# A hybrid decoder trunk on one core: three of four couples of the down projection by seven products

## The chip, the cores and the metric

The kernel runs on one core of one Trainium2 chip. The metric is the device time of that core in microseconds (us), as the median of several runs; lower is better. The engines are TensorE (PE; its weight loads are listed as PEld), VectorE (DVE), ScalarE (ACT), GpSimd (POOL) and SyncE (SP), which here only issues loads.

## The reference, cut to what matters

Two layers run over 576 rows at once (512 prompt rows and 64 sample rows), D = 1024, d_ff = 4096. What the change touches is the end of a layer:

```python
hdn = jnp.square(jax.nn.relu(x @ w_up))
x = layer_norm(DEEPNORM_ALPHA * x + hdn @ w_down, ln2_g, ln2_b)
```

Everything before it in a layer (the input projection, gated convolution, retention, memory attention, the merge) is untouched.

## The kernel before, in words

**Precision.** Every projection is computed with about fp32 precision from three fp32r matmuls: a weight is split into a high part (a rounded copy, `w_hi`) and a low part (the rest, `w_lo`), the rows likewise (`x_hi`, `x_lo` for the layer's x, `b_hi`, `b_lo` for the hidden rows), and hi*hi + hi*lo + lo*hi is accumulated in PSUM. Rows lie along the free axis: 576 columns in two halves of 288 (`COLS[0]`, `COLS[1]`), because a PSUM bank holds 512.

**Stages.** The feed-forward part of a layer runs in four groups g = 0..3 of 1024 hidden columns. A group is an up projection of eight tiles of 128 hidden columns, and a down projection of eight tiles of 128 output columns over those 1024 hidden ones, added into `r`. Two tiles that share one half of the raw weight buffer `stage` are a couple; SyncE loads a couple (1 MB) when the couple before it in that half has been split (`split_done`).

**A plain tile** (`product`) is 8 k-blocks x 3 terms x 2 halves = 48 matmuls of 288 columns. GpSimd makes its high part (one `tensor_scalar`, 1024 elements) and its low part (four `tensor_tensor` of 256) in `split_four`; VectorE adds the result to `r` in `down`, which frees the two PSUM banks (`pair_free`).

**A couple by seven products** (`seven_products`) is one step of the Strassen-Winograd scheme on a 2 x 2 grid: two halves of k, two tiles, two halves of the rows. It takes seven products of 4 k-blocks x 3 terms = 12 matmuls, 84 in all, where two plain tiles take 96. For it one needs four sums of row quarters (`s_raw`, split into `s_hi`, `s_lo`), four sums of weight quarters (`weight_sum`, kept in the PSUM tensor `qb`), high and low parts of three raw quarters (`seven_high` on ScalarE, `raw_low` on GpSimd) and of the four weight sums (`seven_high`, `sum_low` on VectorE), and the results put together (`keep_part` on ScalarE, `quarter_out` on VectorE). Before the change only the up projections of groups 1 to 3 use it; their row sums are those of x and are made once a layer, in group 0.

**The order on each engine is written out by hand**, and each engine works strictly in it, waiting on semaphores. During the seven products of a couple the other engines prepare the next one. After product j, `prod_done` rises, and slot j of the weight buffers may be overwritten. Hidden values leave a couple through `squared` (VectorE), `hidden_high` (ScalarE) and `hidden_low` (GpSimd; for the last couple of a group VectorE, L2263), which raises `hid_ready`; the first plain down tile waits for it block by block.

## Time and profile before

| | |
|---|---|
| median of 3 runs | 2127.92 us (2127.86 to 2128.04) |
| profiled execution | 2128.49 us, span 2126.5 us |
| TensorE busy | 2112.1 us, 99% of the span |
| VectorE, ScalarE, GpSimd busy | 49%, 25%, 62% |
| chain that ended last | TensorE 97%, VectorE 3% |
| DMA | 215.41 MB, mean 101 GB/s |

The span runs from the first to the last instruction of one profiled execution; shares are of the span. Matmuls are pipelined, so a matmul's own length (about 295 ns) is longer than the spacing at which they start. The spacing, and with it the pace of a stretch, is read from the times at which weight loads start.

### The profile page before, as it was taken

How to read it: one execution, taken by the hardware profiler on the slowest of the kernel's cores; microseconds unless marked ns; L12 is line 12 of the kernel's file. 1: busy time of each engine (PE TensorE's matmuls, PEld its weight loads, DVE VectorE, ACT ScalarE, POOL GpSimd, SP SyncE). 2: the span in 40 equal slices, each digit the busy share in tenths (PEclk: the TensorE clock that was granted, in tenths of full speed). 3: DMA queues.
4: the chain of work that ended last, by engine and by line, in shares of the span. 5: the costliest groups of instructions: out<-in, count | busy, mean ns of one | idle time of the engine just before them, and what ended most of it. 6: DMA issues, size and time to landing. Idle time of an engine off the chain costs nothing.

```text
span 2126.5 us, 38102 instructions
## 1 busy us (share of the span) xinstructions
PE 2112.1 (99%) x15732; PEld 2047.6 (96%) x15732; DVE 1045.1 (49%) x1664; ACT 524.8 (25%) x936; POOL 1315.3 (62%) x1555
## 2 busy tenths in 40 slices
PE   9999999999999999999999999999999999999997
PEld 9898999999999999999998989999999999999997
DVE  6156300534278873626781571006324787726257
ACT  4121021041014141414241210210410141514133
POOL 6844558645683947466757346676457748475575
PEclk9999999999999999999999999999999999999999
DMA  5415424234231223222323153332352313222321
GB/s 177 135 51 171 127 82 138 76 107 162 94 100 60 100 80 100 80 84 79 97 72 119 60 167 111 119 120 72 111 176 80 100 56 103 82 80 80 100 94 52
DMA packets 200325, 215.41 MB, mean 101 GB/s; under 512 B 5601, under 2 KB 192993, under 8 KB 200161
## 3 DMA queue, kind: packets, MB, share of 16 engines
q1 hardware_dynamic: 170688, 172.84, 25.4%
q10 hardware_dynamic: 29472, 40.20, 5.6%
q8 instruction: 125, 2.05, 0.4%
q14 instruction: 40, 0.32, 0.0%
HBM read 199.06 MB, written 13.97 MB: 100 GB/s over the span
## 4 chain that ended last, share of the span: by engine, by line
PE 97%; DVE 3%; ACT 0%; issue 0%; ACTq 0%; DVEq 0%
PE gp L585 53%; PE gp L1113 13%; PE gp L608 9%; PE gp L599 7%; PE qb L688 7%; PE gp L765 3%; PE qb L765 2%; PE gp L955 1%; PE gp L943 1%; PE qb L728 1%; DVE r L2166 1%; DVE x_lo L2072 0%; PE qb L735 0%; DVE m_lo L1673 0%; DVE r L2063 0%; DVE r L2066 0%
## 5 line engine op out<-in xcount | busy, mean ns | idle before, releaser
L467 POOL TENSOR_TENSOR w_lo<-stage,w_hi 128x256 fp32r<-128x256 f32 x1008 | 816.4, 841 | 91.5 <-ACT w_hi L1207 71.5
L464 POOL TENSOR_SCALAR w_hi<-stage 128x1024 fp32r<-128x1024 f32 x240 | 252.3, 1051 | 497.1 <-PE gp L585 245.0
L585 PE MATMUL gp<-b_hi,w_hi 128*128 128x288 f32 x1408 | 321.5, 295 | 0.0
L585 PE MATMUL gp<-x_hi,w_hi 128*128 128x288 f32 x1408 | 321.2, 295 | 0.0
L585 PE MATMUL gp<-b_hi,w_lo 128*128 128x288 f32 x1408 | 318.4, 293 | 0.0
L585 PE MATMUL gp<-b_lo,w_hi 128*128 128x288 f32 x1408 | 318.4, 293 | 0.0
L585 PE MATMUL gp<-x_lo,w_hi 128*128 128x288 f32 x1408 | 318.2, 293 | 0.0
L585 PE MATMUL gp<-x_hi,w_lo 128*128 128x288 f32 x1408 | 318.2, 293 | 0.0
L585 PEld LDWEIGHTS gp<-b_hi,w_hi 128*128 128x128 f32 x1408 | 231.6, 188 | 2.4 <-issue 2.2
L585 PEld LDWEIGHTS gp<-x_hi,w_hi 128*128 128x128 f32 x1408 | 231.4, 188 | 2.3 <-issue 2.1
L585 PEld LDWEIGHTS gp<-b_lo,w_hi 128*128 128x128 f32 x1408 | 231.5, 188 | 1.0 <-issue 1.0
L585 PEld LDWEIGHTS gp<-x_lo,w_hi 128*128 128x128 f32 x1408 | 231.4, 188 | 0.6 <-issue 0.5
L585 PEld LDWEIGHTS gp<-b_hi,w_lo 128*128 128x128 f32 x1408 | 231.4, 188 | 0.0
L585 PEld LDWEIGHTS gp<-x_hi,w_lo 128*128 128x128 f32 x1408 | 231.4, 188 | 0.0
L499 POOL TENSOR_TENSOR w_lo<-stage,w_hi 128x256 fp32r<-128x256 f32 x144 | 106.4, 764 | 178.2 <-ACT w_hi L1606 178.2
L1194 ACT ACTIVATE gate<-gp,vec 128x576 f32<-128x576 f32 x48 | 35.6, 743 | 350.1 <-PE gp L585 297.2
L2178 DVE TENSOR_TENSOR r<-r,gp 128x576 f32<-128x576 f32 x48 | 36.2, 754 | 166.3 <-PE gp L585 166.3
L1113 PE MATMUL gp<-s_hi,w_hi 128*128 128x288 f32 x384 | 113.4, 295 | 0.0
L1113 PE MATMUL gp<-s_lo,w_hi 128*128 128x288 f32 x384 | 113.3, 295 | 0.0
L1113 PE MATMUL gp<-s_hi,w_lo 128*128 128x288 f32 x384 | 113.1, 294 | 0.0
L599 PE MATMUL gp<-x_hi,w_hi 128*128 128x288 f32 x384 | 86.9, 308 | 0.0
L1113 PE MATMUL gp<-x_hi,w_hi 128*128 128x288 f32 x288 | 85.1, 295 | 0.0
(303 smaller groups left out, 4272.8 us busy)
## 6 DMA issues: line engine op xcount, KB each, us to landing
stage<-in_w_in SPq DMA_DIRECT2D x54, 1024.0 KB, 5.4
stage<-in_w_up SPq DMA_DIRECT2D x32, 1024.0 KB, 5.3
stage<-in_w_down SPq DMA_DIRECT2D x32, 1024.0 KB, 5.1
stage<-in_w_in SPq DMA_DIRECT2D x40, 256.0 KB, 4.2
stage<-in_w_ret_out SPq DMA_DIRECT2D x8, 1024.0 KB, 5.1
stage<-in_w_mem_kv SPq DMA_DIRECT2D x8, 1024.0 KB, 5.0
stage<-in_w_out SPq DMA_DIRECT2D x8, 1024.0 KB, 5.0
s_in_c<-in_ret_state ACTq DMA_DIRECT2D x8, 512.0 KB, 5.0
```

The source lines that it names most:

```text
L464: nc.gpsimd.tensor_scalar(hi, raw, 1.0, 1.0, ALU.mult, ALU.mult).then_inc(hi_done, 1)
L467: ins = nc.gpsimd.tensor_tensor(lo[:, k:k + 2, :], raw[:, k:k + 2, :], hi[:, k:k + 2, :].bitcast(F32), ALU.subtract)
L499: ins = nc.gpsimd.tensor_tensor(lo[:, k:k + 2, :], raw[:, k:k + 2, :], hi[:, k:k + 2, :].bitcast(F32), ALU.subtract)
L585: last = mm(gp[:, 2 * (i % 2) + half, 0:HALF], w[:, i % 4, k * P:(k + 1) * P], x(k, half), start=(k == n == 0), stop=(k == nk - 1 and n == 2))
L599: last = mm(gp[:, 2 * i + half, 0:HALF], w[:, t % 4, k * P:(k + 1) * P], x[:, k, COLS[half]], start=(k == n == 0), stop=(k == KT - 1 and n ...
L608: last = mm(gp[:, j, 0:HALF], w[:, j, k * P:(k + 1) * P], x(k, half), start=(k == n == 0), stop=(k == KT - 1 and n == 2))
L688: return mm(out, lhsT, rhs, start=start, stop=stop, **({"skip_group_check": True} if shared else {}))
L728: return nc.tensor.transpose(out, in_, ident[0:p, 0:p])
L765: last = mm(value_bank(j, t), x, value_rows(w, s, k % 2), start=(k == n == 0), stop=(k == KT - 1 and n == len(terms) - 1))
L1113: last = mm(gp[:, bank, 0:HALF], seven_slot(w, n)[:, k, :], x[k], start=(start and k == m == 0), stop=(k == 3 and m == 2), **({} if start ...
L1194: ins = act_fn(halves(gate[:, i, :]), pair(i % 2), ACT.Sigmoid, bias=vcol(V_BG + br * KT + tile))
L2178: vec_.tensor_tensor(halves(r[:, m, :]), halves(r[:, m, :]), pair(m % 2), ALU.add).then_inc(pair_free[m % 2], 1)
```

## The change

In groups 1 and 2 of each layer, the first couple of the down projection stays plain, and the other three are computed by seven products. The sums of the hidden rows that these need are made for each of the four couples of hidden rows k: three on GpSimd (`hidden_sums`), one on VectorE (`hidden_sum`), then a high part on ScalarE (`hidden_sums_high`) and a low part on VectorE (`hidden_sums_low`). Here a row quarter pairs hidden tile 2k with 2k + 1, so that the sums of a couple can be made as soon as it exists. The raw sums are written where their low parts come later (in part of the constants' table, of `x_lo` and of two buffers). The table is therefore loaded again by ScalarE in group 3 of the first layer, and the matrix of means is moved to its head. ScalarE, no longer GpSimd, makes the high parts of the two plain tiles (`plain_high`). In group 2 the banks alternate the other way (`PLAIN_TWO`, `other_bank`). The results of the down couples are added to `r` in eight additions a couple (`quarter_added`), with two parts copied by ScalarE (`keep_down`). In up couples, VectorE's fourth quarter now comes ahead of the third low part. The cut diff:

```diff
+PLAIN_TWO = ((1, 3), (0, 2))
...
+    h_four = place("h_four", [P, 4, 4, HALF], F32R, a_table)
...
+    raw_0 = place("raw_0", [P, 4, HALF], F32, a_table + 4 * 12 * HALF)
+    raw_1 = c_at("raw_1", [P, 4, HALF], F32, 2 * N + 32 * HALF)
+    raw_2 = place("raw_2", [P, KT, N], F32, a_xlo)
...
+    def other_bank(g, p, down=False):
+        return (0, 3)[(p + (1 if down else 0) + (1 if g == 2 else 0)) % 2]
...
-    def seven_free(eng, l, g, p, n):
-        if p == 0:
-            tile_is_done(eng, l, T_FF + 16 * g - 4 + n // 2)
+    def seven_free(eng, l, g, p, n, down=False):
+        if (down and p == 1 and n < 4) or (not down and p == 0 and g == 1):
+            tile_is_done(eng, l, first_tile(g, p, down) - (2 if down else 4) + n // 2)
         else:
-            eng.wait_ge(prod_done, 7 * pair_no(l, g, p - 1) + n + 1)
+            eng.wait_ge(prod_done, 7 * (pair_no(l, g, p, down) - 1) + n + 1)
...
+        def hidden_sums(l, g, p):
+            t, no = relu_of(p), hidden_no(l, g, p)
+            (a11, a12), (a21, a22) = ([t[:, i, COLS[h]] for i in range(2)] for h in range(2))
+            pool.wait_ge(act_made, 2 * up_no(l, g, p) + 2)
+            minus = nc.gpsimd.tensor_tensor
+            minus(raw_sum(p, 0), a21, a22, ALU.add).then_inc(h_pool, 1)
+            pool.wait_ge(h_pool, 3 * no + 1)
+            minus(raw_sum(p, 1), raw_sum(p, 0), a11, ALU.subtract).then_inc(h_pool, 1)
+            pool.wait_ge(h_pool, 3 * no + 2)
+            minus(raw_sum(p, 3), a12, raw_sum(p, 1), ALU.subtract).then_inc(h_pool, 1)
...
+                    pair_split(l, g, p, False)
+                    if p >= 2 and g < 3:
+                        hidden_sums(l, g, p - 2)
+                if g == 3:
+                    split_four(l, T_FF + 16 * g + 8, behind=(g, pair_no(l, g, 3)))
+                    split_four(l, T_FF + 16 * g + 12)
+                    continue
+                split_four(l, T_FF + 16 * g + 8, high_made=True, behind=(g, pair_no(l, g, 3)), slots=2)
+                hidden_sums(l, g, 2)
+                for p in range(1, 4):
+                    for i in range(3):
+                        raw_low(l, g, p, i, True)
+                        if p == 1 and i == 0:
+                            hidden_sums(l, g, 3)
+                    pair_split(l, g, p, True)
...
+                if down and p == 1:
+                    pe.wait_ge(h_split, hidden_no(l, g, 3) + 1)
                 pe.wait_ge(t_split, 4 * q + 1)
                 one(2, c, rows_sum(0), True)
                 pe.wait_ge(t_split, 4 * q + 2)
-                pe.wait_ge(part_in, 4 * q + 1)
+                d = down_no(l, g, p)
+                kept(1, down_added, 8 * d + 1)
                 one(3, a, rows_sum(1), False)
                 pe.wait_ge(raw_split, 3 * q + 3)
-                pe.wait_ge(part_in, 4 * q + 2)
+                kept(2, down_part, 2 * d + 1)
                 one(4, c, rows_sum(3), False)
                 pe.wait_ge(t_split, 4 * q + 3)
-                pe.wait_ge(part_in, 4 * q + 3)
+                kept(3, down_part, 2 * d + 2)
                 one(5, a, rows_sum(2), False)
                 pe.wait_ge(t_split, 4 * q + 4)
-                pe.wait_ge(quarter_made, 4 * q + 1)
+                if down:
+                    pe.wait_ge(down_added, 8 * d + 2)
...
-                for i in range(4 if last else 8):
+                seven = g in (1, 2)
+                for i in range(4 if last else 2 if seven else 8):
                     product(l, g * 16 + T_FF + 8 + i, g * 8 + (T_FF + 8 + i) // 2, i, *B,
                             wait_k=(lambda k: pe.wait_ge(hid_ready, l * 32 + g * 8 + (k + 1 if first else k // 2 * 2 + 2)
-                                                         + 2)) if i == 0 else None, by_half=(g > 0 and i == 1),
-                            within=(lambda: norm_shift(l, 1)) if last and i == SHIFT_TILES else None)
+                                                         + 2)) if i == 0 else None, by_half=(last and i == 1),
+                            within=(lambda: norm_shift(l, 1)) if last and i == SHIFT_TILES else None,
+                            banks=PLAIN_TWO[i] if g == 2 else None)
+                if seven:
+                    for p in range(1, 4):
+                        seven_products(g, p, True)
...
+            def hidden_sums_high(g, p):
+                no = hidden_no(l, g, p)
+                act.wait_ge(h_pool, 3 * no + 3)
+                act.wait_ge(h_dve, no + 1)
+                for first, raw in raw_sums(p):
+                    ins = act_fn(high_sums(p)[:, first:first + raw.shape[1], :], raw, ACT.Copy)
+                ins.then_inc(h_high, 1)
...
+            def plain_high(g, s):
+                first = T_FF + 16 * g + 8
+                act.wait_ge(prod_done, 7 * pair_no(l, g, 3) + 2 * s + 2)
...
+                    elif g < 3:
+                        plain_high(g, 0)
...
+                if g == 3 and l < DEPTH - 1:
+                    act.wait_ge(prod_done, 7 * pair_no(l, 2, 3, True) + 7)
+                    act.dma_start(table_sb[:, K_COS:K_DMP], table[:, K_COS:K_DMP]).then_inc(rope_in, 16)
+                    act.dma_start(table_sb[:, K_DMP:K_ALL], table[:, K_DMP:K_ALL]).then_inc(table_in, 16)
...
+                    if p >= 2 and g < 3:
+                        hidden_sums_high(g, p - 2)
...
+                raw_to_bank(g, 1, True)
+                hidden_sums_high(g, 2)
+                seven_high(g, 1, 0, True)
+                seven_high(g, 1, 1, True)
+                hidden_sums_high(g, 3)
+                for n in range(2, 7):
+                    seven_high(g, 1, n, True)
+                for p in range(1, 4):
+                    a, after = other_bank(g, p, True), (g, p + 1, True) if p < 3 else (g + 1, 0, False)
+                    def next_high(n):
+                        seven_high(*after[:2], n, after[2])
+                    raw_to_bank(*after)
+                    next_high(0)
+                    next_high(1)
+                    keep_down(g, p, 2, 1, 1)
+                    next_high(2)
+                    keep_down(g, p, 3, a, 2)
+                    for n in range(3, 7):
...
+            def hidden_sum(g, p):
+                t = relu_of(p)
+                dve.wait_ge(act_made, 2 * up_no(l, g, p) + 2)
+                vec_.tensor_tensor(raw_sum(p, 2), t[:, 0, COLS[0]], t[:, 0, COLS[1]], ALU.subtract).then_inc(h_dve, 1)
+            def hidden_sums_low(g, p):
+                no = hidden_no(l, g, p)
+                dve.wait_ge(h_high, no + 1)
+                for (first, lo), (_, raw) in zip(low_sums(p), raw_sums(p)):
+                    many = slice(first, first + lo.shape[1])
+                    ins = vec_.tensor_tensor(lo, raw, high_sums(p)[:, many, :].bitcast(F32), ALU.subtract)
+                ins.then_inc(h_split, 1)
...
+            def quarter_added(g, p, which):
+                q, d, a = pair_no(l, g, p, True), down_no(l, g, p), other_bank(g, p, True)
+                n, parts, column, half, bank = ((1, 0, 0, 0, a), (2, 0, 0, 0, 2), (3, 1, 1, 1, None), (4, 2, 1, 0, None),
+                                                (5, 2, 1, 0, 1), (7, 2, 0, 1, 2), (6, 2, 1, 1, a), (6, 2, 0, 1, a))[which]
+                rows = r[:, 2 * p + column, COLS[half]]
+                dve.wait_ge(prod_done, 7 * q + n)
+                if parts:
+                    dve.wait_ge(down_part, 2 * d + parts)
+                src = part[:, parts, :] if bank is None else gp[:, bank, 0:HALF]
+                vec_.tensor_tensor(rows, rows, src, ALU.add).then_inc(down_added, 1)
+                dve.wait_ge(down_added, 8 * d + which + 1)
+                if which in (4, 5):
+                    dve.sem_inc(pair_free[which - 4], 1)
+            def down_pair(g, p):
+                after = (g, p + 1, True) if p < 3 else (g + 1, 0, False)
+                def made(i):
+                    weight_sum(*after[:2], i, after[2])
+                def low(i):
+                    sum_low(*after[:2], i, after[2])
+                made(1)
+                quarter_added(g, p, 0)
+                quarter_added(g, p, 1)
+                low(1)
+                made(2)
+                made(3)
+                quarter_added(g, p, 2)
+                low(2)
+                made(4)
+                quarter_added(g, p, 3)
+                quarter_added(g, p, 4)
+                low(3)
+                quarter_added(g, p, 5)
+                quarter_added(g, p, 6)
+                quarter_added(g, p, 7)
+                low(4)
...
+                    if g < 3 and p == 3:
+                        hidden_sum(g, 1)
                     quarter_out(g, p, 0)
+                    if g < 3 and p == 3:
+                        hidden_sums_low(g, 0)
                     if more:
                         sum_low(g, p + 1, 1)
                         weight_sum(g, p + 1, 2)
@@ -2249,17 +2479,22 @@
                         sum_low(g, p + 1, 2)
                         weight_sum(g, p + 1, 4)
                     quarter_out(g, p, 1)
+                    if g < 3 and p == 3:
+                        hidden_sums_low(g, 1)
+                        hidden_sum(g, 2)
                     quarter_out(g, p, 2)
                     squared(p, 1)
+                    quarter_out(g, p, 3)
                     if more:
                         sum_low(g, p + 1, 3)
-                    quarter_out(g, p, 3)
                     squared(p, 0)
                     if more:
                         sum_low(g, p + 1, 4)
+                    if g < 3 and p == 0:
+                        hidden_sum(g, 0)
...
+                elif g < 3:
+                    hidden_sum(g, 3)
+                    for i in range(1, 5):
+                        weight_sum(g, 1, i, True)
+                    hidden_sums_low(g, 2)
+                    down(g, 0)
+                    hidden_sums_low(g, 3)
+                    down(g, 1)
+                    for i in range(1, 5):
+                        sum_low(g, 1, i, True)
+                    for p in range(1, 4):
+                        down_pair(g, p)
```

## Rows read from the trace of the kernel before

**Rows 1.** Page of the profile, busy us of each engine.
```profile
PE 2112.1 (99%) x15732; PEld 2047.6 (96%) x15732; DVE 1045.1 (49%) x1664; ACT 524.8 (25%) x936; POOL 1315.3 (62%) x1555
```

**Rows 2.** Waits of TensorE, whole span: total, times, longest.
```profile
PE gp L608 <- DVE x_lo L2072: 1.2, 3, 0.4
```

**Rows 3.** Timeline, weight loads where three stretches begin: start us, us.
```profile
863.45 0.19 PEld L1113 LDWEIGHTS gp<-x_hi,w_hi 128*128 128x128 f32 x1
...
908.12 0.32 PEld L585 LDWEIGHTS gp<-b_hi,w_hi 128*128 128x128 f32 x2
...
958.31 0.19 PEld L1113 LDWEIGHTS gp<-x_hi,w_hi 128*128 128x128 f32 x1
```

**Rows 4.** Timeline of GpSimd around the handover (merged, xcount).
```profile
901.77 2.83 POOL L467 TENSOR_TENSOR w_lo<-stage,w_hi 128x256 fp32r<-128x256 f32 x4
904.56 2.83 POOL L505 TENSOR_TENSOR b_lo<-relu,b_hi 128x576 fp32r<-128x576 f32 x2
...
908.49 4.82 POOL L467 TENSOR_TENSOR w_lo<-stage,w_hi 128x256 fp32r<-128x256 f32 x4
```

**Rows 5.** Timeline of VectorE around the handover.
```profile
905.30 0.45 DVE L2229 TENSOR_TENSOR relu_odd<-part,gp 128x288 f32<-128x288 f32 x1 [4.34 <-PE gp L1113]
907.36 0.46 DVE L2229 TENSOR_TENSOR relu_odd<-part,gp 128x288 f32<-128x288 f32 x1 [1.60 <-ACT part L1615]
...
909.52 0.76 DVE L2237 SCALAR_TENSOR_TENSOR relu_odd<-relu_odd 128x576 f32<-128x576 f32 x1
910.19 2.52 DVE L2263 TENSOR_TENSOR b_lo<-relu_odd,b_hi 128x576 fp32r<-128x576 f32 x2
914.83 0.75 DVE L2178 TENSOR_TENSOR r<-r,gp 128x576 f32<-128x576 f32 x1 [2.12 <-PE gp L585]
```

**Rows 6.** Timeline of ScalarE in the last up couple.
```profile
902.05 0.41 ACT L1615 ACTIVATE part<-gp 128x288 f32<-128x288 f32 x1 [2.04 <-PE gp L1113]
903.64 0.41 ACT L1615 ACTIVATE part<-gp 128x288 f32<-128x288 f32 x1 [1.18 <-PE gp L1113]
```

**Rows 7.** Groups by form, ScalarE and GpSimd: busy us, mean ns, idle before.
```profile
L1606 ACT ACTIVATE w_hi<-stage 128x512 fp32r<-128x512 f32 x72 | 44.8, 631 | 45.9 <-PE gp L585 38.2 <-PE gp L1113 7.6
...
L1207 ACT ACTIVATE w_hi<-stage 128x1024 fp32r<-128x1024 f32 x28 | 29.5, 1054 | 44.2 <-PE gp L585 42.1 <-DMA stage<-in_w_mem_kv 1.3 <-ACT km L1360 0.4
...
L1592 ACT ACTIVATE s_hi<-s_raw 128x1152 fp32r<-128x1152 f32 x8 | 9.4, 1170 | 71.6 <-DVE s_raw L2190 71.6
...
L561 POOL TENSOR_TENSOR r<-r,racc 128x288 f32<-128x288 f32 x11 | 8.4, 810 | 19.0 <-ACT racc L1540 11.4 <-ACT racc L1518 7.6
```

**Rows 8.** Timelines in group 0: VectorE and GpSimd together and apart.
```profile
728.67 0.88 DVE L2187 TENSOR_TENSOR s_raw<-x_sum 128x288 f32<-128x288 f32 x1
...
745.24 1.36 DVE L2194 TENSOR_TENSOR s_lo<-s_raw,s_hi 128x1152 fp32r<-128x1152 f32 x1 [0.53 <-ACT s_hi L1592]
...
745.26 4.01 POOL L467 TENSOR_TENSOR w_lo<-stage,w_hi 128x256 fp32r<-128x256 f32 x4
...
752.39 0.46 DVE L2187 TENSOR_TENSOR s_raw<-x_sum 128x288 f32<-128x288 f32 x1
```

**Rows 9.** Timelines of VectorE and GpSimd in an up couple.
```profile
869.54 0.69 DVE L2217 TENSOR_TENSOR w_lo<-qb,w_hi 128x512 fp32r<-128x512 f32 x1 [1.98 <-ACT w_hi L1609]
870.15 0.69 DVE L2206 TENSOR_TENSOR qb<-stage,qb 128x512 f32<-128x512 f32 x1
870.87 0.70 DVE L2208 TENSOR_TENSOR qb<-stage,qb 128x512 f32<-128x512 f32 x1
...
872.45 1.44 POOL L499 TENSOR_TENSOR w_lo<-stage,w_hi 128x256 fp32r<-128x256 f32 x2 [3.24 <-ACT w_hi L1606]
```

**Rows 10.** Stretches at the end: busy by engine, granted clock, DMA.
```profile
2114.00:2116.00 2.00, 1.82 (x8) 1.10 (x6) 0.07 (x1) 0.63 (x2) 0.00 (x0) 1.00 0.18 65
...
2119.00:2120.00 1.00, 0.00 (x0) 0.00 (x0) 0.96 (x2) 0.00 (x0) 0.96 (x2) 0.50 0.07 21
```

**Rows 11.** DMA issues of the page: KB, us to landing.
```profile
stage<-in_w_down SPq DMA_DIRECT2D x32, 1024.0 KB, 5.1
```

More of the change, by code:

```diff
@@ L126, in layers @@
     x_hi = place("x_hi", [P, KT, N], F32R)
+    a_xlo = here()
     x_lo = place("x_lo", [P, KT, N], F32R)
@@ L445, in _, with split_four @@
         pool.sem_inc(split_done, RING)
-        def split_four(l, first, rows=(KT, KT), high_made=False, behind=None):
+        def split_four(l, first, rows=(KT, KT), high_made=False, behind=None, slots=RING):
             n = l * TILES + first
-            for s in range(RING):
+            for s in range(slots):
                 if behind is None:
```

230 lines of the change are left out of this document (153 added, 77 removed).

## The prediction

> **What bounds the kernel now.** I read the page's busy times first, then TensorE's waits, then the exact times at which its stretches begin, and last the other engines around one handover. TensorE is busy for 99% of the span [rows 1], and the largest entry among its waits is 1.2 us in the whole execution [rows 2]. So time is set by the number of matmuls, and work that another engine gains or loses counts only if TensorE comes to wait for it.
>
> The stretch that the change touches is the down projection of groups 1 and 2. In layer 0, group 2, the four up couples of seven products start at 863.45, the eight plain down tiles at 908.12 and group 3 at 958.31 [rows 3]. A couple by seven products thus takes (908.12 - 863.45)/4 = 11.17 us (84 matmuls of 0.133), a product 1.6 us, and the down projection 50.19 us: 6.27 us a tile, 12.55 us a couple (96 matmuls). Nothing there waits, but little is to spare at the handover: below.
>
> **What it removes.** Three of four couples in each of two groups and two layers go from 96 to 84 matmuls. A down projection becomes 12.55 + 3 x 11.17 = 46.05 us where it was 50.19, if TensorE never waits: 4.14 us less, four times, 16.6 us. That is all there is to gain. GpSimd also loses its six heavy tiles, but TensorE did not wait for it.
>
> **What it adds: the sums of the hidden rows.** For each of four couples of hidden rows: three sums on GpSimd, one on VectorE, a rounding copy on ScalarE of 1152 elements, a low part on VectorE of 1152. None of these existed before. They cannot start before that couple's hidden values exist, and product 2 of the first down couple (D1) needs all four. I set S, the start of the last up couple, at 908.12 - 11.17 = 896.95 and give times from there. ScalarE's copies of finished products show when a product is reported: the third at 902.05, the fourth at 903.64 [rows 6], so product j at S + 0.3 + 1.6 j. TensorE wants to start the plain tiles at +11.17, D1 at +23.7, and D1's second product at +25.3.
>
> Sums of couples 0 and 1 fall into up couples 2 and 3, where GpSimd rests between its parts; for TensorE they cost nothing. VectorE's share of couple 1 does meet something: before, it is idle from 905.75 to 907.36 [rows 5] (+8.8 to +10.4). Now a 1152 low part (1.36) and a sum (0.46, or 0.88 beside GpSimd [rows 8]; say 0.4 more for each of the two) go in there: 1.8 to 2.6 us into 1.6. The last low parts of the hidden values ended at 910.19 + 2.52 = 912.71 [rows 5]; the last quarter of the first plain tile starts at 908.12 + 0.75 x 6.27 = 912.8. They had 0.1 us; I take them 0.9 later. This alone would cost 0.1 to 1.2 us, but the next chain ends later and swallows it, so it is no term of the sum.
>
> **The chain that sets the end.** It follows from the program orders, and each link waits for the one before:
> 1. ScalarE's copy of plain tile 0, 1.05 us [rows 7], stands behind its copy of the third product (+5.1, 0.41 [rows 6]): done +6.55.
> 2. GpSimd: four low parts 2.83 [rows 4], two hidden low parts 2.83, four low parts 2.83, then three sums for couple 2. One is 0.81 [rows 7], about 0.9 with the wait on the one before: 2.6. Free of contention: +17.6.
> 3. ScalarE: high parts of couple 2, 1.17 [rows 7], then D1's first quarter 0.63: +19.4.
> 4. GpSimd: low part of that quarter 1.44 [rows 9], then, in its order ahead of the second quarter, three sums for couple 3, 2.6: +23.5.
> 5. ScalarE: two high parts of couple 3, 1.3 (the 1152 copy and a second start). VectorE: their low parts, about 1.4. Only then, by VectorE's order, the sum of plain tile 1 into r, 0.75 [rows 5], which frees the PSUM banks that D1's second product writes: +27.0 with 0.05 to 0.1 a handover.
>
> So the second product is wanted at +25.3 and comes at +27.0 even free of contention: 1.7 us late, in every group.
>
> **Contention.** GpSimd and VectorE slow each other when VectorE reads two SBUF tensors. Beside VectorE's 1152 subtraction (1.36) GpSimd's four low parts took 4.01 where they take 2.83, so 1.2 more; a 288 sum took 0.88 beside GpSimd and 0.46 without [rows 8]; at the handover itself four low parts took 4.82, so 2.0 more, beside two squares and two low parts of 576 [rows 4, 5]. GpSimd in the chain is never idle, so what meets it adds: the low part of couple 1, 1.1; the sum for couple 2 and the first square, 0.8; the other square and the hidden low parts, 1.3 (of those 2.0, the rest is the first square); the low part of couple 2 against D1's first quarter, 1.0. Sum 4.2: the second product starts at +31.2, 5.9 us late. Bounds: 1.7 (none) and 6.3 (the sums slowed too).
> The Trainium skill's page "SBUF — State Buffer", section "SBUF: two separate sides", says that such a pair is an exclusive lock held for the whole instruction; by that all 6 us of VectorE's work with two SBUF inputs along the chain would be added, and the product would be 7.7 us late. The rows here show less than that, and I keep them.
>
> Behind it, D1's fourth product needs r to have taken up the first. VectorE must first make low parts 1 to 3 (to +33.0), ScalarE copies the raw quarter (0.6), VectorE makes a weight sum (0.7) and the addition (0.5): +34.8, wanted at +34.4. 0.4 late.
>
> **Down couples in rhythm.** VectorE starts the first low part at 869.54 (6.1 into its couple), and its steps follow at 0.61 and 0.72 [rows 9]. From 6.1 the new order runs: low part 0.61, two weight sums 1.44, addition 0.5, low part 0.61, weight sum 0.72, addition 0.5, addition 0.45, which frees the banks for the next couple at 10.9, wanted at 11.17. But the addition before it reads two SBUF tensors while GpSimd is on the last raw quarter (872.45, 9.0 into its couple, 1.44 long [rows 9]): 0.42 more gives 11.3. Bounds 0 and 0.4 late a couple, I take 0.1 for each of three entries: 0.3 a group.
>
> **At nothing.** Weight loads: each half of the stage is still freed a couple ahead, and a load lands in 5.1 us [rows 11]; if this cover went, the first copy of a couple would wait. The reload of the table in layer 0 is issued by ScalarE at the start of group 3, before anything urgent (its first urgent copy is at 1.9, needed at 4.8), and shares the queues with one weight load that has a couple's time. It would cost a few us once if that cover were missing. The larger first table load is 64 KB more. The swapped order of the fourth quarter and the low part in up couples exchanges 0.5 and 0.6 us on VectorE.
>
> **Sum.** A group pays 5.9 + 0.4 + 0.3 = 6.6 against 4.14 saved: 2.5 more, four times 9.8. The profiled execution took 2128.49, so 2138.3; the median of the runs is 0.57 lower: 2137.7. The change pays only below 4.14 us of waiting a group.
>
> **Rivals.**
> A. *Forecast*, a wait of 5 to 7.5 us a group at D1's second product: 2131.5 to 2141.5. Chance 0.45.
> B. *Other side*: contention hardly adds, because GpSimd and VectorE interleave and ScalarE's hops hide in it. Then a group pays 1.7 + 0.4 = 2.1, and 4 x (2.1 - 4.14) = -8.2: 2119.7. It decides from 4.14 us downwards, that is if contention adds under 2 us of my 4.2. For it: the square at 909.52 took 0.76, uncontended beside GpSimd [rows 5]. Against it: GpSimd's 4.82 in those very microseconds. Chance 0.2 (to 2123.5).
> C. *Between*: contention adds about 2, gain and wait cancel: 2123.7 to 2131.5. Chance 0.18.
> D. *The clock falls*: TensorE stands still 4.5 us in one piece. At the end of the kernel its matmuls end by 2115.8 and the granted clock is 0.50 from 2119 [rows 10], so at most some 3 us of rest brought it to 1.2 GHz. Two products at twice the spacing would cost 3.2 us a wait: 4 x 3.2 on A, 2150. Nothing in the trace says how soon it rises. Chance 0.17.
> The page "TensorE: Matmul & The Clock Gate", section "What's actually happening", has the same rule of an idle array at 1.2 GHz that needs sustained work to rise; the tail agrees for the fall.
>
> **Numbers.** From the bound of 0.2% (4.3 us, about what a measurement of this kernel can tell from no change): faster 0.2 (B), same 0.2 (C and the lowest of A), slower 0.6 (A and D). The range takes C, A and D and B's upper end, 2121 to 2149; the forecast's own is 2131.5 to 2142.
>
> **What would show it.** In the profile after: a wait of 4 to 6 us at the second product of the first down couple, released by VectorE's sum into r of plain tile 1, in all four groups; GpSimd without rest from +6.5 to +29; the four low parts of plain tile 1 at over 4 us; a last quarter of plain tile 0 that waits about 1 us; down couples 11.2 to 11.4 us apart; TensorE's matmuls fewer by 144. Wrong would be: no wait over 2 us there (B), down couples at 12 us (VectorE is the bound), or a granted clock under 1.00 (D).

## The result, and the profile after

The changed kernel takes 2149.2 us (median of 4 runs, 2145.77 to 2149.89), the kernel before 2127.98 beside it: ratio 1.0095, 95% interval 1.0083 to 1.0108. The forecast was 2137.7. It is slower, as forecast, but by twice as much (21.2 us for 9.8), outside the 2131.5 to 2142 of the forecast itself and just outside the range of 2121 to 2149. The profiled execution is the slowest of the four: 2149.89, span 2148.1, so 11.6 above the 2138.3 that the prediction's sum gives for one.

The page's busy times and the chain that ended last (shares of the span), against [rows 1]:

```profile
PE 2117.1 (99%) x15588; PEld 2048.2 (95%) x15588; DVE 1179.1 (55%) x1872; ACT 614.3 (29%) x1084; POOL 1316.2 (61%) x1547
...
PE 92%; POOL 3%; DVE 3%; issue 1%; ACT 0%; ACTq 0%; POOLq 0%; DVEq 0%
```

144 matmuls fewer, and yet TensorE is busy 5 us longer: the first sign that some matmuls ran slower. TensorE's waits, against [rows 2] (total us, times, longest):

```profile
PE gp L667 <- DVE b_lo L2498: 7.4, 4, 1.9
PE gp L1205 <- DVE r L2345: 4.2, 2, 2.2
PE gp L1205 <- DVE r L2347: 4.0, 2, 2.0
```

Line 667 is a plain tile (L585 before), L1205 a product (L1113 before), L2498 the last low parts of the hidden values (L2263 before), L2345 and L2347 the additions of the plain tiles into r (L2178 before). Two rests in each of the four groups: one at the last quarter of plain tile 0, one at D1's second product. They add up to 15.6 us. In the same group as [rows 3], the weight loads with which the stretches begin or after which TensorE had stood still (start us, us, idle before):

```profile
869.24 0.19 PEld L1205 LDWEIGHTS gp<-x_hi,w_hi 128*128 128x128 f32 x1 [0.21 <-issue]
...
904.62 0.19 PEld L1205 LDWEIGHTS gp<-x_hi,w_hi 128*128 128x128 f32 x1 [0.29 <-issue]
...
914.16 0.32 PEld L667 LDWEIGHTS gp<-b_hi,w_hi 128*128 128x128 f32 x2
...
921.10 0.30 PEld L667 LDWEIGHTS gp<-b_hi,w_hi 128*128 128x128 f32 x2 [2.10 <-DVE b_lo L2498]
...
930.46 0.19 PEld L1205 LDWEIGHTS gp<-b_hi,w_hi 128*128 128x128 f32 x1
...
934.46 0.19 PEld L1205 LDWEIGHTS gp<-b_hi,w_hi 128*128 128x128 f32 x1 [2.36 <-issue]
...
945.78 0.19 PEld L1205 LDWEIGHTS gp<-b_hi,w_hi 128*128 128x128 f32 x1 [0.21 <-issue]
...
957.16 0.19 PEld L1205 LDWEIGHTS gp<-b_hi,w_hi 128*128 128x128 f32 x1 [0.21 <-issue]
...
968.53 0.19 PEld L1205 LDWEIGHTS gp<-x_hi,w_hi 128*128 128x128 f32 x1 [0.21 <-issue]
```

From up couple 0 to the next group's is 968.53 - 869.24 = 99.29 us; before it was 958.31 - 863.45 = 94.86 [rows 3]. The four groups take 99.28, 99.29, 99.24 and 99.25: 4.4 more each, 17.7 of the 21.6 us between the two profiled executions. The other 3.9 are not in these groups at all (below). The last up couple starts at S = 902.7 here; D1 starts at 930.46, its second product at 934.46 = S + 31.8, D2 and D3 at 945.78 and 957.16.

The stretches around the two rests (busy us of each engine with the number of instructions, then the granted clock of TensorE, DMA share, GB/s):

```profile
914.00:920.00 6.00, 5.24 (x40) 5.00 (x38) 5.82 (x7) 1.86 (x3) 6.00 (x5) 1.00 0.00 0
920.00:923.00 3.00, 1.90 (x9) 1.90 (x10) 2.97 (x4) 0.00 (x0) 2.92 (x4) 0.76 0.05 12
923.00:926.00 3.00, 3.00 (x18) 3.00 (x17) 2.01 (x4) 1.59 (x2) 1.30 (x2) 0.67 0.97 331
926.00:930.00 4.00, 4.00 (x33) 4.00 (x32) 1.76 (x3) 0.62 (x2) 3.71 (x4) 1.00 0.03 11
930.00:935.00 5.00, 2.84 (x22) 2.64 (x21) 2.82 (x6) 3.72 (x7) 3.49 (x5) 1.00 0.00 0
935.00:938.00 3.00, 3.00 (x15) 3.00 (x15) 2.77 (x5) 1.67 (x3) 0.68 (x2) 0.54 0.53 160
```

Behind each rest, of 2.1 and of 2.4 us (2.2 in the other three groups), the granted clock is at its lower level, 1.2 GHz, for a while: in 935 to 938 TensorE is busy the whole time and starts 15 matmuls where 926 to 930 has 33 in 4 us. The matmuls lie 0.240 apart instead of 0.133, for 3.4 us (935.2 to 938.6). The trace's record of the granted clock has eight such spells, two a group; each begins 0.5 to 1.4 us after TensorE has resumed. (The page "TensorE: Matmul & The Clock Gate" of the Trainium skill, section "What's actually happening", calls 1.2 GHz the state of an idle array. The trace agrees in so far as that level comes behind a rest, 0.54 on average in 935 to 938; TensorE is busy again by then.)

GpSimd, VectorE and ScalarE along the chain, against [rows 4 to 6]:

```profile
909.81 2.83 POOL L522 TENSOR_TENSOR w_lo<-stage,w_hi 128x256 fp32r<-128x256 f32 x4 [4.17 <-ACT w_hi L1745]
912.59 4.16 POOL L560 TENSOR_TENSOR b_lo<-relu,b_hi 128x576 fp32r<-128x576 f32 x2
916.72 4.92 POOL L522 TENSOR_TENSOR w_lo<-stage,w_hi 128x256 fp32r<-128x256 f32 x4
...
923.57 0.80 POOL L572 TENSOR_TENSOR raw<-relu,raw 128x288 f32<-128x288 f32 x1
926.17 2.16 POOL L554 TENSOR_TENSOR w_lo<-stage,w_hi 128x256 fp32r<-128x256 f32 x2 [1.80 <-ACT w_hi L1709]
...
930.04 0.81 POOL L572 TENSOR_TENSOR raw<-relu_odd,raw 128x288 f32<-128x288 f32 x1
```
```profile
911.89 1.96 DVE L2399 TENSOR_TENSOR h_sum<-raw,h_four 128x1152 fp32r<-128x1152 f32 x1
913.78 1.68 DVE L2392 TENSOR_TENSOR raw<-relu 128x288 f32<-128x288 f32 x1
...
918.55 2.49 DVE L2498 TENSOR_TENSOR b_lo<-relu_odd,b_hi 128x576 fp32r<-128x576 f32 x2
...
932.18 0.76 DVE L2399 TENSOR_TENSOR h_more<-raw,x_hi 128x576 fp32r<-128x576 f32 x1 [4.42 <-ACT x_hi L1736]
...
933.53 0.81 DVE L2345 TENSOR_TENSOR r<-r,gp 128x288 f32<-128x288 f32 x2
```
```profile
907.32 1.17 ACT L1736 ACTIVATE h_four<-raw 128x1152 fp32r<-128x1152 f32 x1 [0.34 <-DVE raw L2392]
908.39 0.40 ACT L1721 ACTIVATE part<-gp 128x288 f32<-128x288 f32 x1
908.68 1.05 ACT L1745 ACTIVATE w_hi<-stage 128x1024 fp32r<-128x1024 f32 x1
...
930.89 1.26 ACT L1736 ACTIVATE x_hi<-raw 128x576 fp32r<-128x576 f32 x2 [4.27 <-POOL raw L572]
```

Read from the end: the product at 934.46 waits for VectorE's addition of plain tile 1 (933.53 + 0.81), that stands behind the low parts of couple 3 (932.18), they wait for ScalarE (930.89), and it for GpSimd's last sum (930.85), in front of which GpSimd works from 909.81 with one pause of 1.8 (link 3, ScalarE's turn). GpSimd starts there when ScalarE's copy of plain tile 0 is done (908.68 + 1.05). These are the forecast's links 1 to 5, in its order.

### The profile page after: what moved, and what is told of

It reads as the page before. It is cut to its first block, busy times and chain, and to the rows that moved or that the text cites. A ratio compares the mean times of both kernels' runs of the same rounds, so it can differ in the third digit from the quotient of the medians.

```text
span 2148.1 us, 38513 instructions
## 1 busy us (share of the span) xinstructions
PE 2117.1 (99%) x15588; PEld 2048.2 (95%) x15588; DVE 1179.1 (55%) x1872; ACT 614.3 (29%) x1084; POOL 1316.2 (61%) x1547
## 4 chain that ended last, share of the span: by engine, by line
PE 92%; POOL 3%; DVE 3%; issue 1%; ACT 0%; ACTq 0%; POOLq 0%; DVEq 0%
PE gp L667 43%; PE gp L1205 17%; PE gp L690 9%; PE gp L681 7%; PE qb L770 7%; PE gp L847 3%; PE qb L847 2%; POOL w_lo L522 1%; PE gp L1037 1%; PE gp L1025 1%; PE qb L810 1%; POOL b_lo L560 1%; DVE r L2331 1%; POOL w_lo L554 0%; POOL raw L568 0%
## 5 line engine op out<-in xcount | busy, mean ns | idle before, releaser
L519 POOL TENSOR_SCALAR w_hi<-stage 128x1024 fp32r<-128x1024 f32 x208 | 216.7, 1042 | 479.9 <-PE gp L667 244.7
L667 PE MATMUL gp<-x_hi,w_hi 128*128 128x288 f32 x1408 | 321.7, 295 | 0.0
L667 PE MATMUL gp<-x_lo,w_hi 128*128 128x288 f32 x1408 | 318.7, 293 | 0.0
L667 PE MATMUL gp<-b_hi,w_hi 128*128 128x288 f32 x1024 | 239.4, 300 | 7.4 <-DVE b_lo L2498 7.4
L667 PE MATMUL gp<-b_hi,w_lo 128*128 128x288 f32 x1024 | 235.8, 297 | 0.0
L667 PE MATMUL gp<-b_lo,w_hi 128*128 128x288 f32 x1024 | 235.7, 297 | 0.0
L667 PEld LDWEIGHTS gp<-b_hi,w_hi 128*128 128x128 f32 x1024 | 171.7, 191 | 10.8 <-DVE b_lo L2498 8.4
L667 PEld LDWEIGHTS gp<-b_lo,w_hi 128*128 128x128 f32 x1024 | 171.6, 191 | 1.0 <-issue 1.0
L667 PEld LDWEIGHTS gp<-b_hi,w_lo 128*128 128x128 f32 x1024 | 171.6, 191 | 0.0
L2386 DVE TENSOR_TENSOR w_lo<-qb,w_hi 128x512 fp32r<-128x512 f32 x144 | 98.2, 689 | 60.8 <-ACT w_hi L1712 53.8
L1205 PE MATMUL gp<-s_hi,w_hi 128*128 128x288 f32 x384 | 113.5, 296 | 0.0
L1205 PE MATMUL gp<-s_lo,w_hi 128*128 128x288 f32 x384 | 113.3, 295 | 0.0
L1205 PE MATMUL gp<-s_hi,w_lo 128*128 128x288 f32 x384 | 113.0, 294 | 0.0
L1205 PE MATMUL gp<-x_hi,w_hi 128*128 128x288 f32 x336 | 99.9, 297 | 0.4
L1205 PE MATMUL gp<-x_lo,w_hi 128*128 128x288 f32 x336 | 99.3, 296 | 0.0
```

The costliest lines, as they stand in the source:

```text
L519: nc.gpsimd.tensor_scalar(hi, raw, 1.0, 1.0, ALU.mult, ALU.mult).then_inc(hi_done, 1)
L667: last = mm(gp[:, bank, 0:HALF], w[:, i % 4, k * P:(k + 1) * P], x(k, half), start=(k == n == 0), stop=(k == nk - 1 and n == 2))
L1205: last = mm(gp[:, bank, 0:HALF], seven_slot(w, n)[:, k, :], x[k], start=(start and k == m == 0), stop=(k == 3 and m == 2), **({} if start ...
L2386: vec_.tensor_tensor(seven_slot(w_lo, n), t_sum(i - 1), seven_slot(w_hi, n).bitcast(F32), ALU.subtract).then_inc(t_split, 1)
```

## The experiments

Times are medians; ratios are to the kernel before, timed beside each, and their intervals reach 2 to 4 us to either side, so small steps are read from the profiled execution. "A group" is the time from one group's first up couple to the next group's, 94.86 before and 99.26 after.

**Fillers.** Matmuls of 224 columns into unused columns of PSUM, so that TensorE never rests.

```diff
+                    if fill and k == 6:
+                        filler(18)
                     wait_k(k)
...
+                if down and p == 1:
+                    filler(32)
                 pe.wait_ge(raw_split, 3 * q + 2)
```

> Adds matmuls of 224 columns into unused PSUM columns, 18 ahead of the last quarter of the first plain down tile and 32 ahead of the first down couple's second product, in groups 1 and 2, so that TensorE doesn't rest there; the output is the same. Theory 1 (the second product starts when the chain of the other engines lets it, 31.7 us after the last up couple's start, whatever TensorE does before): the clock stays at 1.00, only the low spell behind that product is won, 1.5 us a group, 6 in all: 2143. Rival (both low spells cost): 3.0 us a group, 2137. Rival (the clock costs nothing, the waits are all): 2149 or more.

2143.91 us, ratio 1.0071 (1.0054 to 1.0088), 5.3 under the changed kernel. Nothing of the chain was touched, and D1's second product stays at S + 31.8. The clock does not fall:

```profile
935.00:938.00 3.00, 2.62 (x20) 2.41 (x19) 2.58 (x6) 1.66 (x5) 2.83 (x4) 1.00 0.80 275
```

A group takes 98.15, 1.1 less. That is what the lower clock costs, four times 1.1 of the 5.3 (the rest is group 0's, below): the spell behind D1's second product. Theory 1 holds, though its 1.5 a group was too much, and its 2143 is met with group 0's help. Part of that spell is no loss: with the clock up, D1's fourth product has to wait 0.64 for r, which the slow matmuls had covered.

**Low parts of couple 1 earlier.** Does the first rest cost anything?

```diff
                         hidden_sums_low(g, 0)
+                        hidden_sums_low(g, 1)
...
-                        hidden_sums_low(g, 1)
                         hidden_sum(g, 2)
```

> VectorE makes the low part of couple 1's sums right behind that of couple 0, ahead of the second quarter, where it sits idle for 2.0 us and GpSimd rests. Theory 1: the wait of 2.2 us in the first plain tile and the low clock behind it go, but the second product still waits for the chain, which becomes shorter by 1.0 to 1.4 us as GpSimd is met by one long subtraction less: one rest of about 5 us, 4 to 6 us less in all: 2143 to 2145. Rival (the two waits add): 2.2 + 1.6 a group, 15 less: 2134.

2148.13, ratio 1.0096 (1.0079 to 1.0113): 1.1 less than the changed kernel, where some 5 were expected by the one theory and 15 by the other. TensorE's waits:

```profile
PE gp L1205 <- DVE r L2345: 8.5, 2, 4.2
PE gp L1205 <- DVE r L2347: 8.3, 2, 4.2
PE gp L667 <- DVE b_lo L2498: 2.3, 4, 0.6
```

The rest at tile 0 falls from 2.13 to 0.86, and its spell of low clock is gone. Yet the next rest grows from 2.4 to 4.4, because its end is set by the chain, which came only 0.6 earlier (S + 31.2). So the two rests do not add up, as the prediction had it: the chain swallows the first. The low clock behind the longer rest lasts 3.4 us in the two groups of layer 0, which take 98.7, but 6.8 us in those of layer 1, which take 99.5 and 99.3, no less than without the edit; 1896 to 1899 lies in the first of these:

```profile
1896.00:1899.00 3.00, 2.33 (x10) 2.36 (x11) 2.92 (x5) 1.45 (x4) 1.39 (x2) 0.50 0.11 17
```

**The addition that frees the bank first.** Two entries of `quarter_added` swapped.

```diff
-                ... (3, 1, 1, 1, None), (4, 2, 1, 0, None), (5, 2, 1, 0, 1), ...
+                ... (3, 1, 1, 1, None), (5, 2, 1, 0, 1), (4, 2, 1, 0, None), ...
```

> In a down couple VectorE's addition that frees PSUM banks for the next couple comes one place earlier. Theory: the wait of 0.27 us at the start of each couple that follows a down couple goes, three a group: 3.2 less, 2146. Rival (that wait is for something else): 2149.

2143.57, ratio 1.0075 (1.0058 to 1.0092). The waits of 0.2 to 0.3 at D2, D3 and the next up couple are all gone. The four groups take 98.52, 97.65, 99.59 and 97.63. The first has both spells of low clock, as in the changed kernel, and there the edit gives 0.8, so 3.1 of the 5.6. The other three differ from it by the clock alone. In the second and the fourth, the rest at D1's second product is as long as ever, 2.25 and 2.24, and the clock stays up; that gives 0.9 more. In the third, the rest of 2.08 at tile 0 brings no spell, the one at D1's second product so becomes 3.70, and its spell lasts 6.8 us; that costs 1.1. The stretches behind the rests that end at 932.48, at 1880.90 and at 1894.20:

```profile
934.00:937.00 3.00, 2.62 (x20) 2.42 (x19) 2.41 (x6) 2.58 (x5) 1.51 (x3) 1.00 0.83 252
...
1881.00:1884.00 3.00, 3.00 (x23) 3.00 (x24) 2.90 (x5) 0.00 (x0) 2.84 (x4) 1.00 0.39 122
...
1894.00:1897.00 3.00, 2.77 (x11) 2.80 (x12) 2.80 (x6) 1.45 (x3) 0.95 (x2) 0.50 0.21 42
```

So a rest of 2.1 to 2.3 us can bring the lower clock and need not, in one and the same program. What decides it no run here shows. The rest of the gain is not this edit's: it lies in group 0, in which nothing was changed (below).

**Seven products without the chain.** The sums of hidden couples 2 and 3 left out, so that the rest of the change stands by itself.

```diff
-                    return [[high_sums(k)[:, i, :] for k in range(4)], [low_sum(k, i) for k in range(4)]]
+                    return [[high_sums(k % 2)[:, i, :] for k in range(4)], [low_sum(k % 2, i) for k in range(4)]]
...
-                hidden_sums(l, g, 2)
```

> Leaves out the sums of hidden couples 2 and 3 on all engines; the down couples' sum products read those of couples 0 and 1 in their place (so the down projection of groups 1 and 2 is another one; the number of matmuls, weight loads and copies is that of the changed kernel). So the chain from the last hidden values to the first down couple is gone, and the rest of the change stays. If the forecast's account is right, a group keeps the 4.14 us saved and pays only 0.27 for each of three entries, 0.35 at the last up couple, up to 0.5 at tile 0 and up to 1.5 at the first down couple's fourth product: 2 to 3 us; 2119 to 2124 with the fast pace of group 0, up to 3.8 more with the slow one; no low clock. If the seven products themselves are dearer in the down projection than in the up projection, the couples lie over 11.6 us apart and it takes over 2130.

2123.76, ratio 0.9979 (0.9970 to 0.9988). No low clock, and few waits:

```profile
PE gp L664 <- DVE b_lo L2492: 3.6, 4, 0.9
...
PE gp L1202 <- DVE r L2425: 1.0, 4, 0.3
```

The group of layer 0 that begins at 812.98 (ends at 906.19 with the same point of the next group) takes 93.21; 94.86 less the forecast 4.14 saved is 90.72, and its waits are 1.18 at tile 0, 0.51 at D1's fourth product, 0.27 and 0.26 at entries and 0.35 at the last up couple: 2.57, together 93.29. So the saving of 4.14 is real, and the chain, with the clock that it pulls down, costs 99.26 - 93.21 = 6.05 a group, 24 us in all.

**Reordered.** Both edits above, and the work moved so that the chain is short: the sums of couple 3 by VectorE, ScalarE's raw quarters ahead of the sums' high parts, the additions of plain tiles 0 and 1 ahead of the low parts.

```diff
+                    hidden_three(g)
                     hidden_sum(g, 3)
...
-                    hidden_sums_low(g, 3)
                     down(g, 1)
+                    hidden_sums_low(g, 3)
```

> The two edits before, and the chain shortened: VectorE makes the sums of couple 3, GpSimd makes the low parts of the two quarters without sums in between, ScalarE makes the high parts of these two quarters ahead of the sums' high parts, and VectorE adds plain tile 1 into r ahead of couple 3's low part. By the durations of the profile after, the second product is then at most 1 us late and the third too, with no rest long enough for the clock: a group pays 1.0 + 0.35 against 4.14, 11 us less than before over four groups; with the slower pace of group 0 that the profile after shows (3.8) that is 2121. Rival (contention between VectorE and GpSimd is what costs, wherever the work stands): 2 to 3 us late and low spells, 2130 to 2135.

2126.96 (2122.9 to 2128.47), ratio 0.9991 (0.9981 to 1.0000). A group takes 93.8, 5.5 less than after the change and 1.1 less than before it, and no rest brings the clock down. The expected 2121 was missed: a group pays 3.1, where 1.35 were expected. D1's second product no longer waits, but its fourth does, for 1.6, and tile 0 for 0.9. The rests that are left in a group, besides 0.35 at the last up couple (weight loads behind which TensorE had stood still):

```profile
914.37 0.30 PEld L669 LDWEIGHTS gp<-b_hi,w_hi 128*128 128x128 f32 x2 [0.82 <-DVE b_lo L2516]
925.82 0.30 PEld L1207 LDWEIGHTS gp<-h_four,w_hi 128*128 128x128 f32 x2 [0.26 <-issue]
929.00 0.30 PEld L1207 LDWEIGHTS gp<-h_four,w_hi 128*128 128x128 f32 x2 [1.57 <-issue]
```

**Reordered, more.** Three of these four waits attacked, each by one move.

```diff
+                    sum_low(g, 1, 1, True)
+                    quarter_added(g, 1, 0)
+                    sum_low(g, 1, 2, True)
...
+                    hidden_sum(g, 2)
                     hidden_three(g)
```

> The reordered kernel (2127.0) with four waits a group left: 0.35 at the last up couple's second product, 0.87 at the last quarter of plain tile 0, 0.33 and 1.63 at the first down couple's third and fourth products. Three further moves: VectorE's sum of hidden couple 2 stands behind the low parts of the hidden values; in up couple 2 the last quarter_out, which frees the banks, stands ahead of the square; the first two additions into r of the first down couple stand between the low parts instead of behind all four. Theory 1 (each wait belongs to one program order, and the waits add up since TensorE has no other slack): the waits of 0.35, 0.87 and 1.63 go to at most 0.3 together, 2.5 us a group, and the kernel takes 2117, some 2115 to 2120, 11 below the kernel before. Theory 2 (the work of VectorE and GpSimd as a whole is too much for this stretch, so that a wait removed comes back at the next place): at most 1 us a group is gained, 2123 to 2127.

2131.92, ratio 1.0014 (1.0005 to 1.0023): worse than the kernel that it was meant to improve, a plain miss of theory 1 and above theory 2's 2123 to 2127 as well; only that theory's mechanism, waits that come back elsewhere, is seen. The 0.35 is gone; the rest came back elsewhere, and more of it. VectorE's sum of couple 2, moved out of an idle moment, now stands in its unbroken row of work (0.98 at 914.28), and everything after it is late: 1.0 at tile 0, 0.5 and 0.4 at D1's first two products, 1.2 at the third, 1.1 at the fifth.

```profile
PE gp L1207 <- DVE w_lo L2391: 4.0, 4, 1.1
PE gp L1207 <- ACT part L1731: 3.3, 4, 0.8
PE gp L669 <- DVE b_lo L2519: 2.9, 4, 0.8
```

**Additions between.** The same with VectorE's sum of couple 2 back in its idle moment, with the second of the two additions one low part later, and with ScalarE's copy of the third product ahead of the next couple's raw quarter. The three differ together, so what each of them is worth stays open.

```diff
+                    if p == 1:
+                        keep_down(g, p, 2, 1, 1)
                     raw_to_bank(*after)
```

> The reordered kernel (2127.0) again, with VectorE's sum of hidden couple 2 left in its idle place, the last quarter_out of up couple 2 ahead of the square, the first addition into r of the first down couple behind its first low part and the second behind the third, and ScalarE's copy of the third product ahead of the raw quarter for the next couple. Theory 2 (VectorE is never idle from 911.8 to 928.4 in the reordered kernel, so that every microsecond put there is paid at the end of it, and every one taken away is won): nothing is added on that path; the waits of 0.35 and 1.63 go, 0.87 and 0.33 stay, some 0.2 to 0.5 comes at the fourth or fifth product: 1.5 us a group, 2121, some 2119 to 2123. Theory 3 (the whole stretch is bound by VectorE and ScalarE together, whatever the order): 2126 or more, with a wait of over 1 us at the fourth or fifth product.

2126.12 (2123.68 to 2126.95), ratio 0.9988 (0.9979 to 0.9997). The 1.57 and the 0.35 are gone, but 1.0 has come at D2's start and the wait at tile 0 has grown from 0.87 to 1.2. Against the reordered kernel 0.8 us of the expected 6 came, less than the intervals can tell apart: the time is theory 3's, though the wait stands at D2's start and not at D1's fourth or fifth product. What each move gave at one place was here mostly taken back at the next.

**Where the rest of the time went: group 0.** The 576 matmuls of group 0's twelve plain tiles are the same instructions in every kernel here. They took 74.89 and 74.88 us in the two layers before, and 76.80 and 76.79 after; in the first three experiments one, one and none of the two layers took the longer time. Here the weight loads at both ends of that stretch in layer 0, first of the changed kernel:

```profile
693.16 0.19 PEld L667 LDWEIGHTS gp<-x_hi,w_hi 128*128 128x128 f32 x1
...
769.96 0.19 PEld L1205 LDWEIGHTS gp<-x_hi,w_hi 128*128 128x128 f32 x1
```

and of the kernel before:

```profile
693.70 0.19 PEld L585 LDWEIGHTS gp<-x_hi,w_hi 128*128 128x128 f32 x1
...
768.59 0.19 PEld L1113 LDWEIGHTS gp<-x_hi,w_hi 128*128 128x128 f32 x1
```

TensorE never waits in it, and the granted clock is 1.00: the spacing is 0.1333 instead of 0.1300. The change also moves the constants' table, with its block for the means to the front, and some small buffers. Five kernels ask what of that does it; the first four are the kernel before with nothing but the edit named.

```diff
-K_MEAN = K_ID + P
+K_MEAN = 0
+K_COS = K_MEAN + P
...
     table_sb = place("table_sb", [P, K_ALL], F32)
-    vec = place("vec", [P, V_ALL], F32)
     tmp = place("tmp", [P, 2, N], F32)
+    place("h_rest", [P, 1192], F32)
+    vec = place("vec", [P, V_ALL], F32)
```

Both parts of this diff:

> The kernel before, with nothing but the new places of the constants' table, of tmp and of the small buffers behind them, and the larger first load. The plain tiles of group 0 (576 matmuls, the same instructions in every kernel here) took 74.88 us in both layers of the kernel before, and 74.88 or 76.79 in the changed ones, changing by layer and by run. If the places in SBUF or the load bring the slow pace, this kernel shows 76.79 in some layer or run times spread up to 2131.8. If it is something of the program with the seven products in the down projection, this kernel takes 2127.9 to 2128.5 in all its runs with 74.88 twice. I hold the second likelier, 2 to 1.

2130.34 (2128.74 to 2132.25), ratio 1.0009 (1.0000 to 1.0018), with 76.79 in one layer of its profile. My likelier theory, that the seven products were behind it, is wrong. The first part alone:

> The kernel before, with the table's block for the means at its start, and so the larger first load; all buffers stay where they were. The kernel with order and places together took 2130.34 (2128.7 to 2132.3) with the slow pace in group 0 of layer 1. If the order of the table (the place of the weights of the statistics' matmuls, which stand ahead of these plain tiles) brings it, this one takes 2129.7 to 2132.3 in most runs and the next kernel 2127.9 to 2128.7 in all; the other way round if the places do. Both slow would mean that the pace hangs on something that any small change shifts. I hold the last likelier, since neither touches a buffer of the plain tiles.

2131.91 (2128.62 to 2132.69), ratio 1.0016 (1.0007 to 1.0025), with 76.79 in one layer of its profile. The second alone:

> The kernel before, with tmp, vec and the small buffers behind them at their new places, the table's order and loads as before. See the kernel with the table's order alone: 2127.9 to 2128.7 in all runs if the order brings the slow pace, 2129.7 to 2132.3 in most if the places do or if anything does.

2128.18 (2127.71 to 2129.18), ratio 1.0000 (0.9991 to 1.0009), 74.88 in both layers. So it is the order of the table, and not any small change, which I had held likelier. Then the order with the loads as before, the block for the means by a third small one:

```diff
-        sp.dma_start(table_sb[:, 0:K_DMP], table[:, 0:K_DMP]).then_inc(rope_in, 16)
+        sp.dma_start(table_sb[:, K_COS:K_DMP], table[:, K_COS:K_DMP]).then_inc(rope_in, 16)
```

> The kernel before with the table's block for the means at its start (as in the kernel with the table's order alone, 2131.91, mostly both layers at the slow pace), but with the first load of the size it had before: the block comes by a third, small load. If its place in SBUF brings the slow pace of group 0 (the statistics' matmuls ahead of these plain tiles read it as weights), this takes 2130 to 2132.7 in most runs; if the larger first load does, 2127.5 to 2129 in all. I hold the place likelier, 3 to 1, since the load is long over when group 0 of either layer begins.

2131.79 (2130.01 to 2132.68), ratio 1.0014 (1.0005 to 1.0023), and its layer 0 has the longer time too:

```profile
693.99 0.19 PEld L586 LDWEIGHTS gp<-x_hi,w_hi 128*128 128x128 f32 x1
...
770.78 0.19 PEld L1114 LDWEIGHTS gp<-x_hi,w_hi 128*128 128x128 f32 x1
```

So not the size of the first load, but the places of the table's blocks in SBUF. Last, on the "additions between" kernel, the table in its old order and the block for the means in a buffer of its own:

```diff
-    per_d = table_sb[:, K_MEAN:K_MEAN + P]
+    per_d = mean_sb[:, :]
```

> The kernel with the additions between the low parts (2126.12, 2123.7 to 2127.0, group 0 slow in both layers of its profile), with the table in the order of the kernel before and the block for the means in a buffer of its own behind the scratch place, loaded by itself. If the block's place at the head of the table, or the shift of the rest of the table by it, brings the slow pace, group 0 takes 74.88 twice and the time is 2122.5 to 2123.7 in all runs, 5 below the kernel before. If any place other than the old one brings it, this one stays at 2124 to 2127.

2125.06 (2123.94 to 2126.43), ratio 0.9984 (0.9975 to 0.9993), and 76.79 in both layers of its profile. Here the rest of the table stands as before, the means' block is elsewhere, and the slow pace stays. (`tmp` and the small buffers are moved here too; their move alone did nothing.) This is the fastest complete kernel found, 3.5 us under the one before timed beside it; it is 1.1 under its parent, less than the two intervals can tell apart.

## Why the prediction was wrong

Right in sign and in the wait at D1's second product, 11.6 us short in the sum for the profiled execution. Point by point:

- **The saving**, 4.14 a group: right. The kernel without the chain takes 93.21, where saving and waits make 93.29.
- **The chain**: right in every link, S + 31.8 for S + 31.2, so 6.45 late for 5.9; four times 0.55 is 2.2. The contention was sized right in total: against the uncontended 2.83, 2.83, 2.83 and 1.44, GpSimd's runs of low parts along the chain took 2.83, 4.16, 4.92 and 2.16, which is 4.1 more for the 4.2 forecast. What was short is link 1: GpSimd starts at S + 7.1 (909.81) and not at S + 6.6. TensorE waits 0.3 at the last up couple's second product, which the forecast had not seen, and ScalarE's copy of the third product (908.39) stands behind the high part of couple 1's sums (907.32 + 1.17).
- **VectorE beside GpSimd**: the forecast let a sum and a low part take 0.4 more each; they took 1.68 and 1.96 where 0.46 and 1.36 are uncontended [rows 8]. One by one, the operations of the two engines end in turn: VectorE's low part at 913.85, GpSimd's first hidden low part at 915.14 (912.59 + 2.55), VectorE's sum at 915.46, GpSimd's second at 916.75 (915.10 + 1.65). That is what the page "SBUF — State Buffer" of the Trainium skill, section "SBUF: two separate sides", would lead one to expect, an exclusive lock held for the whole instruction. The 7.7 that the prediction took from it added all of VectorE's 6 us to GpSimd; 4.1 came. An operation of VectorE does not cost GpSimd its whole length: here the 1.36 cost 1.14 (2.55 for 1.41) and the 0.46 cost 0.24 (1.65 for 1.41).

```profile
912.59 2.55 POOL L560 TENSOR_TENSOR b_lo<-relu,b_hi 128x576 fp32r<-128x576 f32 x1
...
915.10 1.65 POOL L560 TENSOR_TENSOR b_lo<-relu,b_hi 128x576 fp32r<-128x576 f32 x1
```

- **Tile 0**: the wait was 2.1, over the 0.1 to 1.2 given, mainly for the time that VectorE lost beside GpSimd. That the chain swallows it is shown by the run that took most of it away and gained little.
- **The step that failed: the clock was no term of the sum.** The prediction put it into rival D alone, for one rest of 4.5 us, from [rows 10]. The rest came in two pieces of 2.1 and 2.2 to 2.4 us, and in this execution each of the eight brought the lower clock. From D1's second product to D2 are 945.78 - 934.46 = 11.32; less 72 matmuls of 0.133 and D2's own wait of 0.27 that leaves 1.48 a group, 5.9 in all. The first spell costs nothing, since TensorE would only have waited longer for the chain. D gave 2150 and came nearest in time, yet by luck: it priced a spell at 3.2, and the fillers show 1.1 net (0.9 in the kernel that frees the bank first, between groups with the spell and without). The stated range was said to take D, but ends at 2149, below D's own 2150.
- **D1's fourth product**, 0.4: hidden by the slow matmuls, so 1.6 less in all; 0.64 with the fillers.
- **Entries**: 0.3 a group forecast, 0.68 measured (0.27, 0.21, 0.2 over 11.17), 1.5 in all. The bound of 0.4 each held, the value taken from within it was too low. Swapping two additions removed them.
- **Group 0**: 3.8 in the profiled execution, 0 to 3.8 by run. "At nothing" listed the table's reload and its larger load; its places were not thought of.

The sum: 2.2 + 5.9 - 1.6 + 1.5 + 3.8 = 11.8, for 11.6. Two of these terms differ from run to run: group 0's, as the table's runs show, and the clock's, as the kernel that frees the bank first shows (the four runs of the changed kernel have mean granted clocks of 0.992, 0.992, 0.995 and 0.993). That fits its spread over 4 us, where the kernel before, in any of its sets of runs, spreads over at most 1.6; which of the two made which run was not separated.

Rival B's point of decision, 4.14 us of waiting a group, was right: the reordered kernel pays 3.1 (93.8 - 90.72) and is a little faster, the one without the chain 2.5. That contention hardly adds was wrong.

## What to carry to other kernels

When TensorE is the bound and an edit makes it rest, price the rest twice: once as waiting, once as the slow matmuls that can follow it, and ask for each rest whether something later would have absorbed it. Count the waits that end last: of two rests before one chain the first was free, and taking it away won 0.6 us a group in two groups and nothing in the other two. And a saving in matmuls is worth only what the other engines' longest unbroken row of work leaves of it: of the 37.8 us between the changed kernel and the full saving (2149.2 less 2127.98 - 16.6) the reorderings brought 24 back, 22 of them with the first, and the further ones mostly moved the wait.

## What the runs showed of the hardware

- In the changed kernel, eight rests of 2.1 to 2.4 us were each followed by 3.4 us at the lower clock, 0.240 between matmuls instead of 0.133. With two additions swapped, seven rests of 2.1 to 2.3 were followed by such a spell four times and by none three times. Rests of 3.7 and 4.4 were followed by 3.4 us of it twice and by 6.8 us three times; rests of up to 1.6 (in the reordered kernel) by none.
- The same 576 matmuls, without a wait and at a granted clock of 1.00, took 74.88 or 76.79 us (0.1300 or 0.1333 each), by layer and by run. Only kernels whose block for the means, which the statistics' matmuls ahead of that stretch read as weights, had another place in SBUF than before showed the longer time: of the five kernels of that series, the four with the block moved, and not the one with other buffers moved. Why its place should count, and why the pace then changes from run to run, stays open; TensorE last reads the block 22 us before that stretch begins (at 670.5 of 693.2 in the changed kernel), and no run tested whether this has to do with it.
- Two engines that contend both lose: GpSimd's two low parts took 4.16 for 2.83 while VectorE's two operations took 3.64 for 1.82, each ending about its own length (to within 0.15) after the other's had ended.
